# Fewer, larger blocks of attention work between the K projection's matmul groups

## The diff under test

The list is put in another order; the operations and their sizes stay. gate_turn and the three turns of a slot stand in one block after five fills (before: gate_turn after one, turns after four, five and six); both weighings stand in one block, four fills later (before: four fills, weigh, two fills, weigh). The gate_split and the turn_splits follow the block of turns. The extra splits move behind the turns, the mask of the next pair stands ahead of them, and in slot 6 the split of ("Y", 1, 2) and the load of ("G", 0, 0) come behind the mask instead of ahead of it.

```diff
+TO_TURNS, TO_WEIGHINGS = 5, 4
...
+    def turns(pr):
+        nonlocal out
+        if pr:
+            out += [("gate_turn", pr - 1)]
+        out += [("turn", pr, 0), ("turn", pr, 1), ("turn", pr, 2)]
+        if pr:
+            out += [("gate_split", pr - 1)]
+        out += [("turn_split", pr, r) for r in range(3)]
...
         out += [("reduce", pr), ("bias", pr + 1), ("exp", pr)]
         if pr == PAIRS - 2:
             load(("E", 0, 0))
-        fill(1)
-        if pr:
-            out += [("gate_turn", pr - 1), ("gate_split", pr - 1)]
-        if pr < PAIRS - 2:
-            split(*EXTRA[pr][0:1])
-        else:
-            split(("Y", 1, 2))
-            out += [("mask", pr + 1)]
-            load(("G", 0, 0))
-        fill(3)
-        out += [("turn", pr, 0), ("turn_split", pr, 0)]
-        fill(1)
-        out += [("turn", pr, 1), ("turn_split", pr, 1)]
-        fill(1)
-        out += [("turn", pr, 2), ("turn_split", pr, 2)]
+        fill(TO_TURNS)
+        turns(pr)
+        out += [("mask", pr + 1)]
         if pr == PAIRS - 2:
             break
-        out += [("mask", pr + 1)]
+        load(*LOADS[pr])
+        split(*EXTRA[pr][0:1])
+        fill(TO_WEIGHINGS)
+        out += [("weigh", h0), ("v_split", h1 + 1), ("weigh", h1), ("gate", pr)]
         split(*EXTRA[pr][1:])
-        load(*LOADS[pr])
-        fill(4)
-        out += [("weigh", h0), ("v_split", h1 + 1)]
-        fill(2)
-        out += [("weigh", h1), ("gate", pr)]
-        fill(4)
-
+        fill(2 * KT - TO_TURNS - TO_WEIGHINGS)
+
+    split(("Y", 1, 2))
+    load(("G", 0, 0))
     split(("Y", 0, 3))
     load(("G", 0, 1))
-    fill(6)
+    fill(2 * KT - LEAD - TO_TURNS)
     out += [("k_drains",), ("weigh", h0), ("v_split", h1 + 1), ("weigh", h1), ("gate", pr)]
...
     out += [("exp", pr)]
-    fill(1)
-    out += [("gate_turn", pr - 1), ("gate_split", pr - 1)]
     split(("G", 0, 1))
     load(("G", 1, 1))
-    fill(3)
-    out += [("turn", pr, 0), ("turn_split", pr, 0)]
-    fill(1)
-    out += [("turn", pr, 1), ("turn_split", pr, 1)]
-    fill(1)
-    out += [("turn", pr, 2), ("turn_split", pr, 2), ("p_split",), ("root_table",)]
+    fill(TO_TURNS)
+    turns(pr)
+    out += [("p_split",), ("root_table",)]
     split(("G", 0, 2))
     load(("G", 1, 2))
     split(("G", 0, 3))
-    fill(3)
+    fill(TO_WEIGHINGS)
     out += [("weigh", h0), ("weigh", h1), ("gate", pr)]
```

## The computation

```python
def rmsnorm(x, g): ...                                  # x * rsqrt(mean(x^2) + eps) * g

def fox_mixer(h, w_in, b_f, w_out):                     # 16 heads of 64, D = 1024, SEQ = 1024
    q, k, v, z, fl = split(h @ w_in)
    cum = cumsum(log_sigmoid(fl + b_f))
    s = q @ k.T / sqrt(64) + cum[t] - cum[s]            # causal mask
    o = softmax(s) @ v
    return (o * silu(z)) @ w_out

h = rmsnorm(x, ln_pre)
x = x + rmsnorm(fox_mixer(h, ...), ln_post)
gate = sigmoid(x @ ple_w_gate + ple_b_gate)
x = x + (p @ ple_w_proj) * gate                         # depth 1: this layer only
```

## Where the time went without the edit

| | before |
|---|---|
| median of 3 runs | 293.62 us (293.01 to 294.42) |
| the profiled execution's own time | 292.88 us |
| its span (slowest core) | 291.1 us |
| TensorE busy | 283.2 us (97%) |
| VectorE, ScalarE, GpSimd busy | 139.4, 146.4, 127.3 us |
| load of a pair's early bias (lpcb<-scratch, 512 KB), issue to landing | 5.6 us |
| first fills of slots 0, 3, 6 and 7 begin at | 139.67, 189.40, 239.20, 255.80 us |
| TensorE's wait for the last gate_split (VectorE qt L1134) | 0.3 us |
| its waits in the eight slots and up to there, for data | none longer |

### Its profile

One profiled execution on the slowest core, in us unless ns is written; L12 is line 12 of the kernel. 1 busy time (PEld: TensorE's weight loads), 2 busy tenths in 40 slices (PEclk: granted clock), 3 DMA queues, 4 the chain that ended last, 5 costly groups with the idle time before them and its releaser, 6 DMA issues.

```text
span 291.1 us, 4343 instructions; the slowest of 8 cores (288.5 to 291.1 us)
## 1 busy us (share of the span) xinstructions
PE 283.2 (97%) x1684; PEld 247.9 (85%) x1684; DVE 139.4 (48%) x274; ACT 146.4 (50%) x225; POOL 127.3 (44%) x78
## 2 busy tenths in 40 slices
PE   8989999999999999899999999999999999999894
PEld 8889999999999988788787878888787878877684
DVE  2565337114920374772635364373535454552782
ACT  4566696135311475846634334374544527655561
POOL 3000004820301133607855554649597865996300
PEclk9999999999999999999999999999999999999999
DMA  7999992372056259791421505052283707369601
GB/s 165 298 313 338 335 323 65 79 261 80 0 154 215 74 154 284 244 243 50 101 82 36 217 16 167 3 177 75 52 274 103 224 0 189 123 173 214 226 1 72
DMA packets 17444, 45.13 MB, mean 155 GB/s; under 512 B 2288, under 2 KB 3712, under 8 KB 17424
## 3 DMA queue, kind: packets, MB, share of 16 engines
q1 hardware_dynamic: 16688, 44.32, 49.9%
q10 hardware_dynamic: 432, 0.53, 0.9%
q0 software_dynamic: 304, 0.02, 0.2%
HBM read 44.25 MB, written 0.60 MB: 154 GB/s over the span
## 4 chain that ended last, share of the span: by engine, by line
PE 78%; DMA 7%; POOL 6%; ACT 3%; DVE 2%; SPq 1%; issue 1%; DVEq 0%; ACTq 0%
PE ps L678 37%; PE ps L616 29%; PE ps L750 4%; DMA v<-x_t 3%; DMA wraw<-w_units 2%; PE ps L716 2%; DMA v<-p_t 2%; PE ps L707 2%; POOL xh L549 2%; POOL xl L549 2%; PE ps L730 2%; PE ps L736 1%; POOL vs L549 1%; POOL lpcb L577 1%; POOL vs L581 1%; DVE vs L952 1%
## 5 line engine op out<-in xcount | busy, mean ns | idle before, releaser
L678 PE MATMUL ps<-xh,wsp 128*128 128x512 f32 x224 | 81.1, 413 | 0.0
L678 PEld LDWEIGHTS ps<-xh,wsp 128*128 128x128 f32 x224 | 42.2, 188 | 11.0 <-issue 2.5
L616 PE MATMUL ps<-wsp,xh 128*128 128x336 f32 (+2 forms) x192 | 45.7, 322 | 1.2 <-DVE wsp L952 1.2
L678 PE MATMUL ps<-xl,wsp 128*128 128x512 f32 x112 | 44.1, 394 | 0.0
L616 PEld LDWEIGHTS ps<-wsp,xh 128*128 128x128 f32 x192 | 33.2, 188 | 1.7 <-DVE wsp L952 1.5
L616 PE MATMUL ps<-wsp,xl 128*128 128x336 f32 (+2 forms) x96 | 30.8, 321 | 0.0
L914 ACT ACTIVATE lpcb<-lpcb,nmax 128x512 f32<-128x512 f32 x16 | 11.2, 725 | 26.1 <-DVE nmax L1102 26.1
L678 PEld LDWEIGHTS ps<-xl,wsp 128*128 128x128 f32 x112 | 21.3, 190 | 2.9
L581 POOL TENSOR_TENSOR vs<-v,vs 128x512 fp32r<-128x512 f32 x16 | 19.0, 1194 | 8.0 <-ACT vs L909 7.9
L577 POOL TENSOR_TENSOR lpcb<-lpcb,mask_sb 128x1024 f32<-128x1024 f32 x8 | 19.2, 2395 | 7.5 <-DMA lpcb<-scratch 7.5
L1071 DVE TENSOR_TENSOR ps<-ps,rstd_b 128x512 f32<-128x512 f32 x14 | 9.7, 696 | 26.1 <-PE ps L678 26.1
(11 more groups left out here) (199 smaller groups left out, 607.9 us busy)
## 6 DMA issues: line engine op xcount, KB each, us to landing
wraw<-w_units SPq DMA_DIRECT2D x29, 512.0 KB, 6.3
lpcb<-w_units SPq DMA_DIRECT2D x12, 512.0 KB, 6.4
lpcb<-x_n SPq DMA_DIRECT2D x8, 512.0 KB, 9.3
lpcb<-scratch SPq DMA_DIRECT2D x8, 512.0 KB, 5.6
v<-x_t SPq DMA_DIRECT2D x5, 512.0 KB, 12.0
lpcb<-scratch SPq DMA_DIRECT2D x16, 128.0 KB, 3.0
wraw<-w_units SPq DMA_DIRECT2D x4, 384.0 KB, 6.6
wraw<-w_units SPq DMA_DIRECT2D x4, 320.0 KB, 8.2
```

The costliest lines, as they stand in the source:

```text
L616: m = mm(ps[:, t, 0:w], (xh, xl)[S_HALF[e]][:, k, t * P:(t + 1) * P], w_cols(u, M_HALF[e], slice(k % 2 * w, (k % 2 + 1) * w)), start=(k == ...
L678: i = mm(into, lhs, rhs, start=(first and e == 0 and kind != "G"), stop=(last and e == MMS - 1))
```

## Measured

Change in run time: +1.0%.

| | before | changed |
|---|---|---|
| median | 293.54 us | 297.0 us |
| ratio to before, 95% interval | | 1.0101 (1.0074 to 1.0128) |
| profiled execution's own time | 292.88 us | 296.24 us |
| its span (slowest core), shortest core | 291.1, 288.5 us | 294.4, 289.0 us |

The change makes the kernel 1.0% slower.

The account below looks back on a forecast made before the run. TensorE was taken to bound the slots, with a chain through GpSimd ending together with it. 293.62 - 0.3 (joining) + 1.9 (GpSimd) + 0.2 (stalls in slot 7) gave 295.4 us, with 8 chances in 10 between 293.2 and 297.2.

Parts of the forecast that it names:

- Joining blocks saves almost nothing, 0.05 us per slot, about 0.3 us in all: TensorE, slots up to 6: joined pairs save a slow start of about 0.08 us; the longer block gives nearly all back.
- The saving of 2.6 us, named as the strongest way to the other side: Each of 29 removed blocks gives back 0.09 us, GpSimd's delay is absorbed: 291.0 us; faster by over 0.5% got 0.10.
- The bunched turn_splits end just in time: ScalarE and VectorE, behind the K drain: splits end about 0.2 us before the weighing asks for them; counted as nothing.
- GpSimd gets 1.9 us later in slot 6: Mask (2.35 us) waits for its load until 246.6; with the split (2.39 us) it ends near 251.4 instead of 249.50.
- The delay passes to the end one to one: From 249.50 GpSimd works without a break, so its 1.9 us in slot 6 should pass to the kernel's end.
- The chain runs through the load of p_t to the last gate_split: Near the end: from GpSimd's last V split to the load of p_t (5.10 us), then to the last gate_split.
- The late load of G(0,0) lies beside the chain: Slot 6: the load waits for GpSimd's split; ScalarE holds the last pair's exps back about 1.9 us, beside the chain.

## Afterwards

### Why the prediction was right in direction and cause, and short in size

**The main cause is one swap in slot 6.** The changed list puts the mask of the last pair ahead of the split of ("Y", 1, 2) on GpSimd. GpSimd used to do this split while the pair's bias was still on its way; now it waits for the bias with nothing to do (4.26 us on the slowest core) and does the split afterwards. (Before, it stood idle as long, 4.23 us, but ahead of the split, for ScalarE's part of it.) It has no pause from there to the load of p_t (the per-layer input), which now starts 14.16 us after the mask begins instead of 11.82. On the slowest core TensorE stands 2.07 us ahead of the first product that reads p_t (the first E group). With split, mask and load of G(0,0) put back where they were in slot 6, and the joined blocks kept, the kernel took 293.39 us (ratio 0.9999 to before, 0.9967 to 1.0031); with the swap alone made in the kernel before, 295.38 us (1.0071, 1.0028 to 1.0115); the full change is at 1.0101 (1.0074 to 1.0128). So the swap alone makes most of the loss, or all of it.

Point by point:

- *Joining blocks saves almost nothing, 0.05 us per slot, about 0.3 us in all.* The sum came out right, with some luck in its parts. Six of the first seven slots take 0.05 to 0.13 us less (slot 3: 16.52 us instead of 16.60). Slot 5 takes 0.30 us more, because there too the mask now stands ahead of a split that TensorE needs; the forecast did not have this. With slot 6's entries put back, the first E group comes 0.29 us sooner after the first logits than before. Two weighings apart take 2 x 1.07 us up to the next group, joined 2.21: what the slow first matmul behind a block (0.48 instead of 0.39 us) gives back, the longer block nearly takes again. The saving of 2.6 us, named as the strongest way to the other side, was not there.
- *The bunched turn_splits end just in time.* Right: in the changed kernel no weighing waits for them, on any core.
- *GpSimd gets 1.9 us later in slot 6.* The mechanism is right, the size is too small for the slowest core. The 1.9 us were worked out with a landing of 5.6 us for the bias load, the median of eight such loads; on the slowest core it landed after 7.40 us. Counted from the first logits (the start of slot 0), the load of p_t starts there 124.53 us in, before 120.93: 3.6 us later, of which the mask's later start is 1.26 and the split behind it 2.34. The trace of the kernel before already held larger landings: on four of its cores GpSimd waited for this load, and the mask began 6.35 to 7.11 us after the issue. With 7.11 the same sum gives 3.3 us (an estimate). Cores of the changed kernel where the mask began 4.9 to 5.4 us after the issue lost little or nothing (153.5 to 154.0 us from first logits to end, before 152.9 to 153.8); the one with 7.5 took 157.2.
- *The delay passes to the end one to one.* This step failed. On the slowest core 3.6 us at the load of p_t became 1.94 us at the first E group and 4.1 us at the end (157.2 us from first logits to end instead of 153.1; the span grew by 3.3 only, as the slots began 0.8 us sooner). The first part shrank because there was slack: before, the low part of p_t was ready at 265.26 us and the group that reads it began at 266.56. Then it grew by 2.2 us. Behind the stop the granted clock was 0.50, that is 1.2 GHz, from 268 to 270 us and back at 1.00 from 271; a group of three 128x512 matmuls took 1.4 us from start to start instead of 0.7. And TensorE waited 0.96 us for the load of the gate's bias row, issued by GpSimd at 266.28 (before 263.52), which needed 8.41 us (before 7.7).
- *The chain runs through the load of p_t to the last gate_split.* On the slowest core it did not end there. The low part of p_t began at 266.86 us, directly behind GpSimd's own splits and its issue of the bias row; ScalarE's copy of p_t had ended at 266.62. The chain that ended last leaves GpSimd through the load of the bias row. It is the same lateness of GpSimd, by another way. On the other seven cores TensorE did wait for the last gate_split, 0.7 to 1.4 us, before at most 0.6.
- *The late load of G(0,0) lies beside the chain.* It held no weighing back on any core of the changed kernel. A run in which VectorE made the low part of ("Y", 1, 3) left that load late and took 294.57 us (1.0051, 1.0014 to 1.0088); there TensorE did wait 0.47 and 0.78 us for work behind G(0,0) and G(0,1), but the load of G(0,1) had been issued later than in the changed kernel, behind a GpSimd split that took 3.39 us instead of 2.40. How much the late load of G(0,0) alone would cost was not measured.

The windows of the slowest core, over 268 to 276 us (length, busy time of PE, PEld, DVE, ACT and POOL, granted clock, DMA share, GB/s), of the kernel before and of the changed kernel:

```profile
268.00:276.00 8.00, 6.93 (x35) 5.24 (x35) 4.91 (x14) 3.88 (x10) 3.75 (x2) 1.00 0.77 258
268.00:276.00 8.00, 7.04 (x26) 4.90 (x26) 3.06 (x9) 3.77 (x9) 4.74 (x2) 0.82 0.99 311
```

So 295.4 us was forecast, +1.8; measured was +3.0 by the ratio (+3.5 by the medians). The missing part is the late landing on the slowest core and what follows a stop of TensorE there: the lower clock and the later bias row.

### What to carry to other kernels

In a list that all engines walk, moving an entry for TensorE's sake also sets the order on the others. Before moving, look at each engine for work that fills a wait for a transfer: it must stay ahead of what waits. Price a wait for a transfer not by the median landing but by the slowest landing among the cores, since the slowest core sets the time; and before hoping to gain by fewer switches, compare one joined and one separate block in the trace, which often holds both.

### What the hardware showed that was not expected

- GpSimd and VectorE held each other up when both worked with two inputs in SBUF (the on-chip memory). A 128x1024 subtraction takes 1.22 us on VectorE and 2.40 on GpSimd by itself. Where they overlapped, in the run with the low part of ("Y", 1, 3) on VectorE, that engine's row is 1.80 us (251.61 to 253.41) and GpSimd's, from 252.27, is 3.39: VectorE seems to have waited for the GpSimd instruction that ran to 252.3, and GpSimd then until 253.4. In the run with the low part of ("Y", 1, 2) on VectorE, behind a mask on GpSimd, VectorE's row is 2.85 us and GpSimd's next one 3.38:

```profile
246.31 2.41 POOL L570 TENSOR_TENSOR lpcb<-lpcb,mask_sb 128x1024 f32<-128x1024 f32 x1 [1.31 <-DMA lpcb<-scratch]
246.94 2.85 DVE L945 TENSOR_TENSOR xh<-wraw,xh 128x1024 fp32r<-128x1024 f32 x1 [0.16 <-ACT xh L789]
248.67 3.38 POOL L542 TENSOR_TENSOR xl<-lpcb,xl 128x1024 fp32r<-128x1024 f32 x1
```

  The Trainium skill, "SBUF — State Buffer", section "Who interferes with whom", says that a VectorE instruction with two SBUF inputs contends with a GpSimd instruction that reads SBUF, and calls what they share an exclusive lock. These rows agree: the added times (1.0 us on GpSimd, 0.6 and 1.6 on VectorE) fit turns of one whole instruction, not a shared rate. So moving the split of ("Y", 1, 3) to VectorE brought the load of p_t forward by 1.4 us, not by 2.34.
- The same 512 KB load, issued at the same place of the program, let the mask begin after 4.9 us on one core and 7.5 on another of the same execution.
- A stop of TensorE of 2.07 us (slowest core of the changed kernel) was followed by a granted clock of 0.82 over 268 to 276 us, one of 2.0 us (slowest core with the swap alone) by 0.83. On the cores of these two executions with stops of 0.2 to 1.2 us at the same place, the mean granted clock of the whole span was 0.997 to 1.000.
